# The last layer norm of a transformer step: affine steps moved to VectorE, statistics to its row sum and ScalarE

**Profiler page.** How to read it: one execution, slowest core, us unless ns; L and a number is a source line. 1 busy time by engine, 2 the same in 40 slices (tenths; PEclk the granted TensorE clock), 3 DMA queues, 4 the chain that set the end, 5 groups by cost and what they waited for, 6 DMA issues and landing times. The chain is left out here.

```text
span 1295.3 us, 16601 instructions
## 1 busy us (share of the span) xinstructions
PE 1170.6 (90%) x5385; PEld 793.8 (61%) x5385; DVE 549.1 (42%) x1494; ACT 346.3 (27%) x787; POOL 199.5 (15%) x210
## 2 busy tenths in 40 slices
PE   5799999999599999999969999459999999999881
PEld 4588888888287878666648887334444444444330
DVE  2422222222256565788856787712211112221166
ACT  2312222222145454555542221101111111111111
POOL 0100000000061000000012432211111111111147
PEclk9799999999899999999979988679999999999986
DMA  8612222222791313111021111357999998889082
GB/s 274 204 39 87 87 87 86 86 79 70 183 339 41 79 39 100 61 60 61 1 71 50 66 65 52 111 181 272 340 353 339 322 331 304 307 312 320 25 316 98
DMA packets 174089, 204.02 MB, mean 158 GB/s; under 512 B 46032, under 2 KB 143760, under 8 KB 174032
## 3 DMA queue, kind: packets, MB, share of 16 engines
q1 hardware_dynamic: 164240, 185.42, 44.5%
q0 software_dynamic: 9792, 17.88, 3.7%
HBM read 171.75 MB, written 47.23 MB: 169 GB/s over the span
## 5 line engine op out<-in xcount | busy, mean ns | idle before, releaser
L902 PE MATMUL ps<-wgu,hgT 128*128 128x512 f32 x512 | 226.9, 596 | 1.5 <-DVE hgT L1561 1.5
L745 PE MATMUL ps<-hk,hq 64*128 64x512 f32 (+9 forms) x416 | 156.1, 502 | 8.5 <-DMA hv<-v_d 4.0
L902 PEld LDWEIGHTS ps<-wgu,hgT 128*128 128x128 f32 x512 | 95.4, 191 | 110.3 <-issue 110.3
L629 PE MATMUL ps<-w_in_sb,xT 128*128 128x512 f32 (+2 forms) x360 | 134.2, 373 | 9.5 <-DVE w_in_rest L1290 9.5
L629 PE MATMUL ps<-w_in_sb,xTl 128*128 128x512 f32 (+2 forms) x360 | 128.8, 358 | 0.0
L776 PEld LDWEIGHTS ps<-hv,pT 128*128 128x128 f32 (+2 forms) x936 | 115.3, 190 | 21.1 <-issue 8.8
L629 PE MATMUL ps<-w_in_rest,xT 128*128 128x512 f32 (+2 forms) x360 | 127.8, 355 | 0.0
L1083 ACT ACTIVATE pr<-ps,nmax 128x1024 f32<-128x1024 f32 (+5 forms) x144 | 102.7, 713 | 84.1 <-DVE nmax L1360 69.2
L776 PE MATMUL ps<-hv,pT 128*128 128x64 f32 (+5 forms) x936 | 121.3, 274 | 0.0
L920 PE MATMUL ps<-wdn,hidT 128*128 128x512 f32 x256 | 115.3, 593 | 1.1 <-DVE hidT L1573 1.1
L1360 DVE TENSOR_REDUCE nmax<-ps 128x1 f32<-128x1024 f32 (+5 forms) x144 | 104.3, 726 | 8.6 <-PE ps L745 4.2
(11 more groups left out here) (178 smaller groups left out, 1534.1 us busy)
## 6 DMA issues: line engine op xcount, KB each, us to landing
wgu<-in_w_exp_gate SPq DMA_DIRECT2D x32, 1024.0 KB, 7.3
wgu<-in_w_exp_up SPq DMA_DIRECT2D x32, 1024.0 KB, 10.6
wdn<-in_w_exp_down SPq DMA_DIRECT2D x32, 1024.0 KB, 13.6
yy<-pair_d SPq DMA_DIRECT2D x8, 1024.0 KB, 12.5
w_in_raw<-in_w_in SPq DMA_DIRECT2D x3, 2048.0 KB, 10.2
x_in<-in_x_prompt SPq DMA_DIRECT2D x8, 512.0 KB, 3.2
w_raw<-in_w_out SPq DMA_DIRECT2D x1, 4096.0 KB, 14.9
xr<-in_x_prompt SPq DMA_DIRECT2D x8, 512.0 KB, 3.3
```

Of the source, the lines that this page charges most:

```text
L629: mm = pe.matmul(ps[:, bank, 0:n], x[p][:, k, :].bitcast(F32R), w[:, k, c0:c0 + n].bitcast(F32R), start=k == 0 and i == 0, stop=k == KD - ...
L745: mm = pe.matmul(ps[0:R, 2 * pair + c0 // 512, 0:c1 - c0], hq[a.hp][m * DD:m * DD + width, a.i * P:a.i * P + R], hk[a.hp][m * DD:m * DD + ...
L902: mm = pe.matmul(ps[:, p, :], hgT[p][:, k, :], wgu[w][:, k, :], start=k == 0, stop=k == KD - 1)
```

**Old kernel.**

| | us |
|---|---|
| median of 3 runs (lowest to highest) | 1299.16 (1298.9 to 1299.76) |
| span of the profiled execution, first to last instruction | 1295.3 |
| last expert's scatter begins | 1227.33 |
| first load of the last stage issued | 1229.97 |
| first sum read by VectorE | 1241.27 |
| last GpSimd addition ends | 1288.30 |

**Computes.**

```python
def layer_norm(x, g, b):
    xf = x.astype(jnp.float32)
    mu = jnp.mean(xf, -1, keepdims=True)
    var = jnp.mean(jnp.square(xf - mu), -1, keepdims=True)
    return ((xf - mu) * lax.rsqrt(var + EPS_LN) * g + b).astype(x.dtype)

def block_output(x, ...):
    ...
    h = layer_norm(ALPHA * x + a, ln1_g, ln1_b)
    return layer_norm(ALPHA * h + hier_moe(h, ...), ln2_g, ln2_b)
```

**Change tried.** For tiles 0 and 1 (`t < FIRST`) VectorE adds the two halves itself, and TensorE begins with tile 2. The instruction that adds the residual also returns the row sum. ScalarE turns it into the negative mean and takes the sum of squares around it with one Square over the row; GpSimd keeps only the reciprocal root. Two VectorE instructions end the norm: (x - mean) * g2b, then the product times the root plus b2b. In each round VectorE does the sum of tile t, the scaling of tile t-1 and the shift of tile t-2.

```diff
-        NF = NT + 1
-        fst = [place(m5, f"fst{t}", [P, 2, 6]) for t in range(NF)]
-        fmv = [place(m5, f"fmv{t}", [P, 2]) for t in range(NF)]
+        NF, FIRST = NT + 1, 2
+        fsum = [place(m5, f"fsum{t}", [P, 1]) for t in range(NF)]
+        fmu = [place(m5, f"fmu{t}", [P, 1]) for t in range(NF)]
+        fsq = [place(m5, f"fsq{t}", [P, 1]) for t in range(NF)]
...
@@ -941,7 +942,7 @@
             hidden_turned(E - 1, TABS - 1)
             down(E - 1, TABS - 1)
-            for t in range(NT + 1):
+            for t in range(FIRST, NT + 1):
                 R, b = rows_of(t), 2 * (t % 4)
                 pe.wait_ge(f_in[t], 16)
                 need(pe, S["sum_read"], t - 3)
@@ -1207,9 +1208,11 @@
             act.wait_ge(S["ln2_in"], 32)
             for t in range(NT + 1):
                 R = rows_of(t)
-                act.wait_ge(S["frstd"], 2 * t + 2)
-                nc.scalar.activation(yy[t][0:R, 1, :], yy[t][0:R, 0, :], ACT.Identity, bias=fve[t][0:R, :],
-                                     scale=frs[t][0:R, :]).then_inc(S["fnorm"], 1)
+                act.wait_ge(S["sum_read"], t + 1)
+                copy(fmu[t][0:R, :], fsum[t][0:R, :], -1.0 / D).then_inc(S["fmean"], 1)
+                act.wait_ge(S["fmean"], t + 1)
+                nc.scalar.activation(y[t % 2][0:R, :], yy[t][0:R, 0, :], ACT.Square, bias=fmu[t][0:R, :],
+                                     accum_out=fsq[t][0:R, :]).then_inc(S["fstat"], 1)
         @block.vector
@@ -1602,29 +1605,39 @@
             y_copy(E - 1, TABS - 1)
             ve_.wait_ge(S["ln2_in"], 32)
-            def fin_stats(t):
-                R = rows_of(t)
-                ve_.wait_ge(S["sum_made"], t + 1)
+            def fin_sum(t):
+                R = rows_of(t)
                 b = 2 * (t % 4)
-                v.scalar_tensor_tensor(out=yy[t][0:R, 0, :], in0=merged[0:R, t, :], scalar=ALPHA,
-                                       in1=ps[0:R, b:b + 2, :].rearrange("p b c -> p (b c)"),
-                                       op0=ALU.mult, op1=ALU.add).then_inc(S["sum_read"], 1)
-                ve_.wait_ge(S["sum_read"], t + 1)
-                for half in range(2):
-                    ch.inc(v.bn_stats(fst[t][0:R, half, :], yy[t][0:R, 0, 512 * half:512 * (half + 1)]))
-                ch.wait()
-                v.bn_aggr(fmv[t][0:R, :], fst[t][0:R].rearrange("p a b -> p (a b)")).then_inc(S["fstat"], 1)
-
-            def fin_mul(t):
-                R = rows_of(t)
-                ve_.wait_ge(S["fnorm"], t + 1)
-                v.tensor_tensor(yy[t][0:R, 1, :], yy[t][0:R, 1, :], g2b[0:R, :], ALU.mult).then_inc(S["fmul"], 1)
-
-            for t in range(NT + 2):
+                if t < FIRST:
+                    ve_.wait_ge(f_in[t], 16)
+                    ch(v.tensor_tensor(yy[t][0:R, 0, :], yy[t][0:R, 0, :], yy[t][0:R, 1, :], ALU.add))
+                    pair = yy[t][0:R, 0, :]
+                else:
+                    ve_.wait_ge(S["sum_made"], t - FIRST + 1)
+                    pair = ps[0:R, b:b + 2, :].rearrange("p b c -> p (b c)")
+                v.scalar_tensor_tensor(out=yy[t][0:R, 0, :], in0=merged[0:R, t, :], scalar=ALPHA, in1=pair,
+                                       op0=ALU.mult, op1=ALU.add, accum_out=fsum[t][0:R, :]).then_inc(S["sum_read"], 1)
+
+            def fin_scale(t):
+                R = rows_of(t)
+                ve_.wait_ge(S["fmean"], t + 1)
+                v.scalar_tensor_tensor(out=yy[t][0:R, 1, :], in0=yy[t][0:R, 0, :], scalar=fmu[t][0:R, :],
+                                       in1=g2b[0:R, :], op0=ALU.add, op1=ALU.mult).then_inc(S["fmul"], 1)
+
+            def fin_shift(t):
+                R = rows_of(t)
+                ve_.wait_ge(S["fmul"], t + 1)
+                ve_.wait_ge(S["frstd"], t + 1)
+                v.scalar_tensor_tensor(out=yy[t][0:R, 0, :], in0=yy[t][0:R, 1, :], scalar=frs[t][0:R, :],
+                                       in1=b2b[0:R, :], op0=ALU.mult, op1=ALU.add).then_inc(S["fin_done"], 1)
+
+            for t in range(NT + 3):
                 if t <= NT:
-                    fin_stats(t)
-                if t >= 1:
-                    fin_mul(t - 1)
+                    fin_sum(t)
+                if 1 <= t <= NT + 1:
+                    fin_scale(t - 1)
+                if t >= 2:
+                    fin_shift(t - 2)
         @block.gpsimd
@@ -1744,20 +1757,10 @@
                 scatter(n * NE - k, TABS - k)
             po.wait_ge(S["ln2_in"], 32)
-            for t in range(NT + 2):
-                if t <= NT:
-                    R = rows_of(t)
-                    po.wait_ge(S["fstat"], t + 1)
-                    g_ = rsqrt(frs[t][0:R, :], fmv[t][0:R, 1:2], fve[t][0:R, :], R, 1, 1.0, EPS_LN)
-                    g_.then_inc(S["frstd"], 1)
-                    po.wait_ge(S["frstd"], 2 * t + 1)
-
-                    ch(g.tensor_tensor(fve[t][0:R, :], fmv[t][0:R, 0:1], frs[t][0:R, :], ALU.mult))
-                    g.tensor_scalar(fve[t][0:R, :], fve[t][0:R, :], -1.0, None, ALU.mult).then_inc(S["frstd"], 1)
-                if t >= 1:
-                    R, u = rows_of(t - 1), t - 1
-                    po.wait_ge(S["fmul"], t)
-                    g.tensor_tensor(yy[u][0:R, 0, :], yy[u][0:R, 1, :], b2b[0:R, :], ALU.add).then_inc(S["fin_done"], 1)
+            for t in range(NT + 1):
+                R = rows_of(t)
+                po.wait_ge(S["fstat"], t + 1)
+                rsqrt(frs[t][0:R, :], fsq[t][0:R, :], fve[t][0:R, :], R, 1, 1.0 / D, EPS_LN).then_inc(S["frstd"], 1)
```

More of the change, by code:

```diff
@@ L313, in build @@
             ln_mul h_done hT_made hT_copied lg_made shift_done exp3_done picks_done hm_done ent_free
-            pre_made rows_done cnt_made swp_done before0
+            pre_made rows_done cnt_made swp_done
             hg_zero hgT_made hgT_copied gu_made silu_done hid_done hidT_made hidT_copied dn_made
-            y_lo y_hi add_done fstat frstd fmul fin_done f_out sum_made sum_read fnorm ln2_in""".split()
+            y_lo y_hi add_done fstat frstd fmul fmean fin_done f_out sum_made sum_read ln2_in""".split()
         S = {n: sem(n) for n in names}
```

**Effect.** Run time went down by 1.0%.

The changed kernel takes 1286.42 us against 1299.16 us, both the median of 13 runs (before 1293.3 to 1312.1, after 1278.2 to 1290.1): a ratio of 0.9897, 95% interval 0.987 to 0.9923, or 12.7 us by the medians. The profiled execution, the fastest of the 13, took 1278.2 us with a span of 1276.4 us, 18.9 us less than the span before. (A run's time lies 1.8 us above its own span here and 1.8 to 2.9 us above it in the other runs; the 4 us named ahead of the prediction are the distance of a median from the span of one faster execution.) The 18.9 us are more than the change gave: 5.3 us of it lie ahead of the last stage, where the last scatter begins at 1222.07 instead of 1227.33 us in code that the change does not touch.

A forecast was written before the change was run, and what follows sets the result against it. It took GpSimd to set the last stage's pace, passing to VectorE: first TensorE sum at 1246.4, plus 30.0 and 2 us, ends at 1278.4 against 1288.30, saving 9.9 us: 1289.3 us, range 1286.0 to 1294.5.

The forecast's parts named there:

- GpSimd set the pace before and shut VectorE out: Last stage before: waits return to one GpSimd instruction every 4.67 us; GpSimd and VectorE exclude each other on two SBUF operands.
- The pace passes to VectorE at three instructions a tile: Last stage after the change: VectorE should set the pace with three instructions of about 1.21 us a tile.
- 32.0 us from TensorE's first sum to the last instruction: End of last stage: 24 VectorE instructions at 1.25 us, 30.0 us, plus 2 us for GpSimd's root or late statistics.
- TensorE's first sum 19.1 us into the stage: Start of last stage: tile 2 lands at 1240.5, TensorE's cold first tile takes 5.87 us, so VectorE reads it at 1246.4.
- The last store, and with it all that follows the last instruction, unchanged: Kernel end: the last store behind the last instruction stays unchanged, so ending at 1278.4 instead of 1288.30 saves 9.9 us.
- The strongest way to the other side: Last stage: VectorE's 24 instructions stretch to 2.05 us, 49.2 us in all, giving 1306.5 us; chance of slower 0.08.
- The two tiles summed by VectorE: Start of last stage: tiles 0 and 1 fit into the gap before VectorE reads TensorE's first tile at 1246.4.

**Why the prediction was right in its direction and short in its size.**

The main cause of the gain is that GpSimd's addition of the bias is gone from the last stage. That addition took 2.35 us a tile, and while it ran, VectorE's instructions with two SBUF operands stood still; its small steps in turn waited for VectorE. Taken out of the kernel before, with the bias left out and nothing else changed, it brings the pace from 4.67 to 3.82 us a tile and the last stage, from the last expert's scatter to the end, from 68.0 to 56.3 us. Put into the changed kernel as an addition that no tile needs, it brings the pace from 3.53 to 5.02 us and the stage from 54.3 to 65.2 us. The change brought the stage to 54.3 us and the time to 0.9897 of before (0.987 to 0.9923). The stages are of one trace for each kernel.

- **GpSimd set the pace before and shut VectorE out: right in the mechanism, though it took both engines.** The forecast read this from a multiply of 1.17 us alone and 2.05 us beside the addition. In each round of 4.67 us the multiply lost 0.85 us to GpSimd's addition (2.06 us against 1.21 without it) and GpSimd's first small step 0.86 us to the multiply (1.05 against 0.19); without these waits either engine's round is 3.8 us, measured for VectorE (3.82), an estimate for GpSimd (4.67 - 0.86). The idle addition shows it directly: a scaling of 1.28 us took 2.76 us and went on 1.08 us past the addition's end, while the sum with its PSUM operand stayed at 1.21 us. The Trainium skill, page "SBUF — State Buffer", section "Who interferes with whom", states that a VectorE instruction with two SBUF inputs contends with a GpSimd instruction that reads SBUF, that the ports they share are an exclusive lock, and that with at most one SBUF input, outside the modes that use two ports, there is no contention. The trace agrees: 2.76 us for the scaling, 1.21 us for the sum.
- **The pace passes to VectorE at three instructions a tile: right.** It is 3.53 us a tile. Neither half of the change gives it alone. With the affine steps on VectorE but the statistics left there too, VectorE is full at 5.04 us a tile, and the time is 0.9977 of before (0.9949 to 1.0005). With the new statistics but the affine steps left where they were, the stage is 65.4 us with ScalarE's normalising of a tile ahead of the next tile's sum of squares, and 71.1 in the opposite order.
- **32.0 us from TensorE's first sum to the last instruction: the step that failed, by size.** The prediction took 24 instructions at 1.25 us and 2 us for waits on GpSimd's root and the last tile's statistics. Measured are 29.0 us: back to back they follow each other every 1.18 us on average (3.53 / 3), less than the 1.22 to 1.28 us that each is recorded with, and the whole wait is 0.51 us, for the last tile's root. There are no gaps to add, and the forecast's own 1.21 us a piece was nearer. GpSimd's steps on one number a row are held up, but the shift that needs them is still a round away.
- **TensorE's first sum 19.1 us into the stage: nearly right, in part by luck.** It came after 19.6 us. TensorE began 0.3 us earlier than forecast, which hid a part of the other miss: its first tile, which began at a granted clock of 0.50, took 6.77 us and not 5.87, as the clock rose 6.1 us after its start where it had risen after 4.3.
- **The last store, and with it all that follows the last instruction, unchanged: a second step that failed, by 1.3 us.** The store is unchanged, 2.9 us from issue to landing, but the end of the kernel does not hang on it. From the last VectorE or GpSimd instruction to the end of the span it was 7.0 us before and is 5.7 us now, and 3.9 to 7.3 us in the eight kernels traced. From GpSimd's last instruction to the end it is 7.0 to 7.3 us in all eight. Before, that instruction was the last addition, which was also the last of all; now it is the last tile's root, done 1.4 us ahead of VectorE's last shift. Why some 7 us follow GpSimd's last work is open.
- **The sum.** 3.0 - 0.6 + 1.3 = 3.7 us more than the 9.9 us forecast makes 13.6 us, the 13.64 by which the stage is shorter; the medians differ by 12.7. The time by the ratio, 0.9897 x 1299.16 = 1285.8 us, lies just under the range from 1286.0, and the median itself, 1286.42, just inside it: the range left 3.3 us for a better outcome than the likeliest case, while the instructions' spacing, the waits on GpSimd and the end had all been taken too long.
- **The strongest way to the other side, VectorE's instructions at 2.05 us, did not come.** With two SBUF operands and a row sum the instruction took 1.224 us, with one operand in PSUM 1.216 us; GpSimd has nothing long left to shut it out. The Trainium skill, page "Vector Engine (DVE) Microarchitecture Reference", section "Points that are easy to get wrong", states that this form halves its throughput with two SBUF sources that are not bf16. Against the form with a PSUM source the trace does not agree, and the measurement decides.
- **The two tiles summed by VectorE were placed right, into the wait for TensorE.** With all nine tiles on TensorE the stage is 55.5 us, so they bring 1.2 of the 13.7 us in these two traces; as TensorE's first tile took 6.77 us in the one and 5.87 in the other, the size is loose.

**What to carry to other kernels.**

A busy share near 100% on two engines, as the 19.69 and 18.66 of 20 us here, can be each engine standing still in the other's favour: look for the same instruction at two lengths, and see what runs beside the longer one. Work that leaves GpSimd for VectorE pays only where VectorE has room, so move something else off VectorE with it, and check the order of the new waits on each engine. Before a sum of back-to-back instructions is made, take their spacing from start to start, not their recorded length. And look which engine's last work the end of the span follows: it need not be the one that feeds the last store.

**What the runs showed of the hardware that was not expected.**

- The same first tile on TensorE, 8 matrix multiplications at a granted clock that begins at 0.50 (the 1.2 GHz level), took 5.87 us before, 6.77 with the change and 5.13 with the idle addition, each behind some 10 to 15 us without work, because the clock rose at another moment each time: by the weight loads, which go from 0.34 to 0.19 us, 4.3, 6.1 and about 3 us after the tile's start. The last two kernels have the same TensorE code, so the 1.6 us between them are a difference of executions. The other five traces have 5.82 to 6.04 us.
- The end of the span follows GpSimd's last instruction by 7.0 to 7.3 us in all eight traces, of which 6.8 to 7.0 us go to the rest of a closing step on its queue; the last store lands ahead of that, 2.9 us after its issue.
- Returning the row sum adds an entry of 0.08 us on VectorE, at whose start the next instruction starts as well; returning the sum of squares adds one of 0.19 us on ScalarE.
- The first GpSimd step of the root, on one number a row, takes 0.19 us alone and up to 1.94 us beside VectorE's instructions with two SBUF operands; its second step takes 0.55 us, and up to 2.67 us beside them.
